# First loads reordered, and the first projection group computed in two contraction halves

## What was changed

The constants load is split: identity first, the other two blocks between the two weight halves, the rest before the third group. Tokens come in the order block 0, the 8 sample rows, block 1. The first weight group is loaded in two halves of the contraction. GpSimd issues most of its small loads after the first group has landed, and its state loads after the second. Tiles 4 to 7 of the tokens use banks 4 to 7; blocks 0 and 2 of all eight tiles are transposed before block 1. Five products of the identity with itself are added ahead of the transposes. The definitions of GpSimd's load helpers only move up and are cut from the diff. The first group runs four contraction steps for all four output tiles, then the parameter transpose and the norm sum, then the other four steps tile by tile. The epsilon comes from a memset.

```diff
+WARM = 5
...
 
 def make_jobs():
     a, v = JobList(), JobList()
-    for ft in range(KT):
+    for ft in range(4):
         a.add("xT", ft)
     v.add("mixw")
+    for ft in range(4, KT):
+        v.add("xT", ft)
     v.add("prm")
     v.add("norm", 0)
     v.add("prmD")
...
 
         @block.sync
         def _(eng):
-            eng.dma_start(K[:, 0:K_AFTER], consts[:, 0:K_AFTER]).then_inc(ld_k, 16)
-            for i, (t0, n) in enumerate(TOK):
+            eng.dma_start(ident, consts[:, 0:P]).then_inc(ld_k, 16)
+            for i in (0, 2, 1):
+                t0, n = TOK[i]
                 src = ins["x_prompt"][0, t0:t0 + n] if i < 2 else ins["x_sample"][:, 0]
                 eng.dma_start(xtok[0:n, i], src).then_inc(ld_x[i], 16)
 
...
                       [C_Z + 512 * g for g in range(2)] + [C_Q + 3 * D + 512 * g for g in range(2)])
 
             for g, c in enumerate(starts):
+                if g == 0:
+                    for half, landed in enumerate((w_first, w_slot[0])):
+                        eng.dma_start(W[:, 0, 2048 * half:2048 * half + 2048].rearrange("p (k c) -> p k c", k=4),
+                                      w_in[:, 4 * half:4 * half + 4, c:c + 512]).then_inc(landed, 16)
+                        if half == 0:
+                            eng.dma_start(K[:, P:K_AFTER], consts[:, P:K_AFTER]).then_inc(ld_ones, 16)
+                    continue
                 if g == 1:
+                    eng.wait_ge(ld_prm, 16 * 8)
+                if g == 2:
                     eng.dma_start(K[:, K_AFTER:K_N], consts[:, K_AFTER:K_N]).then_inc(ld_kr, 16)
-                    eng.wait_ge(ld_prm, 16 * 8)
                 if g >= 2:
                     eng.wait_ge(a_full, ja["proj", 4 * g - 5] + 1)
                 eng.dma_start(W[:, g % 2].rearrange("p (k c) -> p k c", k=KT), w_in[:, :, c:c + 512]
...
         def _(eng):
             eng.dma_start(dpair[0:KT], ins["d_skip"][0].rearrange("(f h) -> f h", h=2)).then_inc(ld_p, 16)
             eng.dma_start(crow[0:24], ins["state_conv"][0].rearrange("b k c -> (b k) c")).then_inc(ld_p, 16)
...
+            eng.wait_ge(w_slot[0], 16)
             eng.dma_start(wdt, w_in[:, :, C_DT:C_DT + H]).then_inc(ld_s, 16)
             eng.dma_start(dtb, ins["dt_bias"][0:1].to_broadcast([P, H])).then_inc(ld_s, 16)
             eng.dma_start(alog, ins["a_log"][0:1].to_broadcast([P, H])).then_inc(ld_s, 16)
...
             eng.dma_start(rb[:, 0:4], ins["b_router_group"][0:1].to_broadcast([P, 4])).then_inc(ld_r, 16)
             eng.dma_start(rb[:, 4:20], ins["b_router_expert"][0:1].rearrange("o g e -> o (g e)").to_broadcast([P, E])
                           ).then_inc(ld_r, 16)
-
+            eng.wait_ge(w_slot[1], 16)
             eng.dma_start(outs[6][0, :, 0:2], ins["state_conv"][0, :, 1:3]).then_inc(store, 16)
...
-            eng.wait_ge(w_slot[0], 16)
             for b in range(4):
                 s1_load(b)
 
...
                 eng.wait_ge(sq_done, (k + 1) * KT)
                 mm(ps[:, 0:T], ones, sq_end[:, KT - 1], start=False, stop=True).then_inc(a_full, jobs)
 
+            def turn_x(ft, i):
+                t0, n = TOK[i]
+                ps = bank[ja["xT", ft] if ft < 4 else 4 + jv["xT", ft] % 4]
+                return nc.tensor.transpose(ps[:, t0:t0 + n], xtok[0:n, i, ft * P:(ft + 1) * P], ident[0:n, 0:n])
+
             eng.wait_ge(ld_k, 16)
+            for _ in range(WARM):
+                mm(bank[7][:, 0:P], ident, ident, start=True, stop=True)
             eng.wait_ge(ld_mix, 16)
             nc.tensor.transpose(open_v("mixw")[:, 0:KT], mrow[0:KT], ident[0:KT, 0:KT]).then_inc(v_full, 1)
+            eng.wait_ge(v_took, jv["mixw"] + 1)
+            for i in (0, 2):
+                eng.wait_ge(ld_x[i], 16)
+                for ft in range(KT):
+                    turn_x(ft, i)
+            eng.wait_ge(ld_x[1], 16)
             for ft in range(KT):
-                ps = open_a("xT", ft)
-                for i, (t0, n) in enumerate(TOK):
-                    if ft == 0:
-                        eng.wait_ge(ld_x[i], 16)
-                    last = nc.tensor.transpose(ps[:, t0:t0 + n], xtok[0:n, i, ft * P:(ft + 1) * P], ident[0:n, 0:n])
-                last.then_inc(a_full, 1)
+                turn_x(ft, 1).then_inc(a_full if ft < 4 else v_full, 1)
+
             def proj_tile(slot, j, first, n_bank, group=None):
 
                 w = W[:, slot].rearrange("p (k c) -> p k c", k=KT)
                 bank_a(first + j)
                 ps = bank[(n_bank + j) % 4]
                 for k in range(KT):
-                    if group == 0 and j == 0:
-                        eng.wait_ge(raw_ready, k + 1)
                     if group == 1 and j == 0:
                         eng.wait_ge(norm_done, k + 1)
-                    x = RAW[:, k] if group == 0 else hT[:, k]
-                    last = mm(ps[:, 0:T], w[:, k, j * P:(j + 1) * P], x, start=(k == 0), stop=(k == KT - 1))
+                    last = mm(ps[:, 0:T], w[:, k, j * P:(j + 1) * P], hT[:, k], start=(k == 0), stop=(k == KT - 1))
                 last.then_inc(a_full, 1)
 
             def proj_group(g):
...
                 for j in range(4):
                     n = ja["proj", 4 * g]
                     proj_tile(g % 2, j, n, n, g)
-                    if g == 0 and j == 0:
-                        eng.wait_ge(ld_prm, 16 * 8)
-                        nc.tensor.transpose(open_v("prm")[:, 0:R_N], prow[0:R_N], ident[0:R_N, 0:R_N]).then_inc(v_full, 1)
-                    if g == 0 and j == 1:
-                        ps = open_v("norm", 0)
-                        eng.wait_ge(first_sum, KT - 1)
-                        mm(ps[:, 0:T], ones, sq[:, 0], start=True, stop=True).then_inc(v_full, 1)
-
-            proj_group(0)
+
+            def first_group():
+
+                w = W[:, 0].rearrange("p (k c) -> p k c", k=KT)
+                n = ja["proj", 0]
+                eng.wait_ge(w_first, 16)
+                for k in range(4):
+                    eng.wait_ge(raw_ready, k + 1)
+                    for j in range(4):
+                        if k == 0:
+                            bank_a(n + j)
+                        mm(bank[(n + j) % 4][:, 0:T], w[:, k, j * P:(j + 1) * P], RAW[:, k], start=(k == 0), stop=False)
+                eng.wait_ge(ld_prm, 16 * 8)
+                nc.tensor.transpose(open_v("prm")[:, 0:R_N], prow[0:R_N], ident[0:R_N, 0:R_N]).then_inc(v_full, 1)
+                ps = open_v("norm", 0)
+                eng.wait_ge(ld_ones, 16)
+                eng.wait_ge(first_sum, KT - 1)
+                mm(ps[:, 0:T], ones, sq[:, 0], start=True, stop=True).then_inc(v_full, 1)
+                eng.wait_ge(w_slot[0], 16)
+                for j in range(4):
+                    for k in range(4, KT):
+                        if j == 0:
+                            eng.wait_ge(raw_ready, k + 1)
+                        last = mm(bank[(n + j) % 4][:, 0:T], w[:, k, j * P:(j + 1) * P], RAW[:, k], start=False,
+                                  stop=(k == KT - 1))
+                    last.then_inc(a_full, 1)
+
+            first_group()
             eng.wait_ge(drow_ready, 1)
             nc.tensor.transpose(open_v("prmD")[:, 0:KT], drow[0:KT], ident[0:KT, 0:KT]).then_inc(v_full, 1)
             ps = open_v("cst")
...
             eng.dma_start(prow[R_FIN:R_FIN + 8], ins["final_norm_w"].rearrange("(c p) -> c p", p=P)).then_inc(ld_prm, 16)
             eng.dma_start(prow[R_LB:R_LB + 16], ins["lb_logits"].rearrange("r (c p) -> (r c) p", p=P)).then_inc(ld_prm, 16)
 
-            eng.wait_ge(table_in, 1)
+            eng.wait_ge(table_in, 2)
             activation(chips[:, 1:2], chips[:, 1:2], ACT.Sqrt)
 
             def root(k):
...
                 eng.wait_ge(sem_, count)
                 activation(to[:, c], xT[:, c], ACT.Square).then_inc(sq_done, 1)
 
+            for ft in range(4):
+                activation(xT[:, ft], full("xT", ft)[:, 0:T], ACT.Copy).then_inc(a_took, 1)
+            for ft in range(4, KT):
+                eng.wait_ge(v_full, jv["xT", ft] + 1)
+                activation(xT[:, ft], bank[4 + jv["xT", ft] % 4][:, 0:T], ACT.Copy).then_inc(v_took, 1)
             for ft in range(KT):
-                activation(xT[:, ft], full("xT", ft)[:, 0:T], ACT.Copy).then_inc(a_took, 1)
-            for ft in range(KT):
-                square(ft, a_took, ft + 1)
-            eng.wait_ge(ld_kr, 16)
+                square(ft, a_took if ft < 4 else v_took, ft + 1 if ft < 4 else jv["xT", ft] + 1)
             eng.wait_ge(v_full, jv["norm", 0] + 1)
             eng.wait_ge(v_took, jv["prm"] + 1)
             activation(rstd[:, 1], bank[4 + jv["norm", 0] % 4][:, 0:T], ACT.Sqrt, scale=1.0 / D, bias=eps).then_inc(v_took, 1)
...
                 nc.vector.reciprocal(rtok[0:NS, k, 2:3], ps[0:NS, 2:3]).then_inc(rtok_ready, 1)
                 return nc.vector.reciprocal(rtok[:, k, 0:2], ps[:, 0:2])
 
+            nc.vector.memset(eps, EPS).then_inc(table_in, 1)
```

(26 more changed lines are left out.)

## The computation

```python
h = rmsnorm(x, W['norm_mix_w'][i])
mix, conv_new, ssm_new, hg_new = token_mixer(h, ...)     # begins with proj = h @ w_in
x = x + mix
x = x + hier_moe(rmsnorm(x, W['norm_ffn_w'][i]), ...)    # 16 experts
gate = sigmoid(rmsnorm(x, W['norm_ple_w'][i]) @ W['w_ple_gate'][i])
x = x + gate * (p[i] @ W['w_ple_proj'][i])
y = rmsnorm(x, W['final_norm_w'])
```

## Baseline

| | |
|---|---|
| median of three | 650.61 us |
| span of the profiled execution | 645.5 us |
| TensorE (PE) busy | 597.3 us, 93% |
| VectorE (DVE) busy | 292.0 us, 45% |
| ScalarE (ACT) busy | 175.6 us, 27% |
| GpSimd (POOL) busy | 80.8 us, 13% |
| moved by DMA | 179.69 MB, mean 278 GB/s |
| chain that ended last | PE 71%, DMA 20%, DVE 4% |

### Its profile

How to read it: one execution, slowest core, us unless ns; L and a number is a source line. 1 busy time by engine, 2 the same in 40 slices (tenths; PEclk the granted TensorE clock), 3 DMA queues, 4 the chain that set the end, 5 groups by cost and what they waited for, 6 DMA issues and landing times.

```text
span 645.5 us, 9639 instructions
## 1 busy us (share of the span) xinstructions
PE 597.3 (93%) x3802; PEld 392.3 (61%) x3802; DVE 292.0 (45%) x943; ACT 175.6 (27%) x421; POOL 80.8 (13%) x101
## 2 busy tenths in 40 slices
PE   4999999999998999999999699999988887999996
PEld 2788888788587887788786333333332332334684
DVE  2388459568559999454211731100110101116574
ACT  3122427621543433636101411111110100100333
POOL 4200023321011112110000021121111101000000
PEclk9999999999999999999999889999998987989999
DMA  9833354999332776728998599999999999998001
GB/s 262 290 131 131 130 201 143 362 332 334 137 102 72 255 225 204 260 96 306 367 393 355 210 415 382 425 425 427 423 425 424 424 422 421 427 410 319 2 1 67
DMA packets 45705, 179.69 MB, mean 278 GB/s; under 512 B 3932, under 2 KB 12576, under 8 KB 37201
## 3 DMA queue, kind: packets, MB, share of 16 engines
q1 hardware_dynamic: 35136, 147.21, 58.4%
q0 software_dynamic: 10000, 30.67, 14.8%
q10 hardware_dynamic: 520, 1.15, 0.5%
HBM read 167.65 MB, written 17.39 MB: 287 GB/s over the span
## 4 chain that ended last, share of the span: by engine, by line
PE 71%; DMA 20%; DVE 4%; ACT 2%; issue 2%; SPq 1%; DVEq 0%; ACTq 0%
PE bank L919 26%; DMA arena<-in_w_exp_up 15%; PE bank L1380 12%; PE bank L1173 9%; PE bank L1418 6%; DMA arena<-in_w_in 5%; PE bank L1516 4%; DVE arena L1843 1%; PE bank L1391 1%; PE bank L1016 1%; PE bank L1131 1%; PE bank L1077 1%; PE bank L1471 1%; PE bank L950 1%; PE bank L1194 1%
## 5 line engine op out<-in xcount | busy, mean ns | idle before, releaser
L919 PE MATMUL bank<-hT,arena 128*128 128x264 f32 x768 | 175.3, 387 | 1.5 <-DMA arena<-in_w_in 1.5
L919 PEld LDWEIGHTS bank<-hT,arena 128*128 128x128 f32 x768 | 144.4, 190 | 27.4 <-issue 2.3
L1380 PE MATMUL bank<-arena,hT 128*64 128x512 f32 x512 | 123.5, 632 | 15.7 <-DMA arena<-in_w_exp_up 10.5
L1380 PEld LDWEIGHTS bank<-arena,hT 128*64 128x64 f32 x512 | 39.5, 145 | 91.0 <-issue 89.3
L1851 DVE SCALAR_TENSOR_TENSOR hT<-hT,sq,bank 128x256 f32<-128x256 f32 x16 | 7.7, 480 | 137.3 <-ACT hT L1766 137.3
L1843 DVE TENSOR_TENSOR arena<-arena 128x256 f32<-128x256 f32 (+7 forms) x146 | 60.4, 458 | 16.3 <-ACT arena L1658 9.9
L1418 PE MATMUL bank<-arena,sq 128*64 128x512 f32 x256 | 58.5, 598 | 0.9 <-ACT sq L1771 0.9
L1173 PE MATMUL bank<-arena 128*128 128x264 f32 x256 | 58.1, 387 | 1.3 <-issue 1.3
L1173 PEld LDWEIGHTS bank<-arena 128*128 128x128 f32 x256 | 48.3, 190 | 10.4 <-issue 2.3
L1766 ACT ACTIVATE hT<-bank 128x256 f32<-128x256 f32 x16 | 6.1, 383 | 141.8 <-PE bank L1380 141.8
L1588 ACT ACTIVATE arena<-bank 128x264 f32<-128x264 f32 x40 | 15.5, 389 | 105.3 <-PE bank L919 105.3
(11 more groups left out here) (313 smaller groups left out, 643.4 us busy)
## 6 DMA issues: line engine op xcount, KB each, us to landing
arena<-in_w_exp_down SPq DMA_DIRECT2D x16, 2048.0 KB, 19.4
arena<-in_w_exp_gate SPq DMA_DIRECT2D x15, 2048.0 KB, 22.5
arena<-in_w_exp_up SPq DMA_DIRECT2D x15, 2048.0 KB, 27.4
arena<-in_w_in SPq DMA_DIRECT2D x13, 2048.0 KB, 11.8
out<-arena POOLq DMA_DIRECT2D x18, 512.0 KB, 6.4
arena<-in_w_out SPq DMA_DIRECT2D x4, 2048.0 KB, 9.8
arena<-in_state_ssm POOLq DMA_DIRECT2D x8, 512.0 KB, 8.7
arena<-in_state_hgrn POOLq DMA_DIRECT2D x8, 512.0 KB, 4.8
```

What stands on the lines that cost most here:

```text
L919: last = mm(ps[:, 0:T], w[:, k, j * P:(j + 1) * P], x, start=(k == 0), stop=(k == KT - 1))
L1380: last = mm(bank[p][r, :].rearrange("p (w f) -> p w f", w=2), xgT[:, p, k % 4, CAP * (k // 4):CAP * (k // 4) + CAP], gu[:, :, k, FF // 2 * ...
```

## A guess before measuring

The start was taken as bound by the first weight group's landing, with turned tokens close behind, and the expert stage by transfers. An earlier start, shorter first group and normalisation gave 6 to 9 us off: 643.5 us, between 640.0 and 647.0.

## On the chip

The kernel now needs 1.1% less time.

The changed kernel takes 642.55 us, the median of four (642.05 to 645.48), against 651.47 us (649.49 to 654.12) for the kernel before: 8.9 us between the medians. The ratio on record is 0.9888, that is 7.3 us less, with a 95% interval of 0.9848 to 0.9928 (4.7 to 9.9 us less). The profiled execution of the changed kernel took 642.05 us, with a span of 640.3 us.

What follows compares the result with a forecast made beforehand.

Steps and rivals of the forecast that it cites:

- Earlier start: Kernel start: first megabyte of weights and last scaled token tile at about 11 us, so the projection starts 6.5 us earlier.
- The last token tile: Kernel start: the second token half follows ScalarE's 0.39 us copies, so the last scaled tile is there at about 11 us.
- Small loads: Load queues at the start: most small loads leave the stretch that moved only 290 and 267 GB/s; no separate time given.
- First group's length: Projection's first group: stays 17.6 us if the first 16 records take 6.35 us, up to 2.7 us less at 3.57 us.
- 0.5 us given back: End of the projection's first group: the normalisation, now between the halves, gives back about 0.5 us.
- What follows shifts along: After the first group: the transfer-bound expert stage shifts along, because its first loads wait for mixer results.

## Review

### Why the prediction was right

It forecast 643.5 us (640 to 647), 7.1 us less than the 650.61 us of the kernel before; measured were 642.55 us. Its mechanism, an earlier first product behind an earlier landing of weights, is what the traces show. That the size came out so near is in part luck: several terms were off in opposite directions, 1.1 us hang on the moment at which the clock rose in one execution, and of the 8.9 us between the medians the traces show 7.4 us at the start; the other 1.5 us are no more than the interval of 4.7 to 9.9 us leaves open. Its terms were an earlier start (6.5 us), a shorter first group (0 to 2.7 us) and a shorter wait behind it (0.5 us); they add up to 7.0 to 9.7 us, not to the 6 to 9 us that it wrote.

**The main cause is that the first projection product starts at 11.41 us instead of 17.70 us, and that takes three parts of the change at once.** Two things used to end near 15 us or later: the tokens were turned by 14.7 us, and the weights of the whole group landed at 17.66 us, held up by GpSimd's small loads, most of which have rows of 64 bytes or less (with these delayed and nothing else changed, they landed by 14.68 us). The mark is the start of the projection's second group, 36.93 us before and 29.52 us after. In the changed kernel, with the first group made to wait for both weight halves, it comes 3.97 us later (33.49 us); with the small loads back at the start, 4.68 us; with the tokens turned tile by tile, and only after all blocks had landed, 4.40 us. These are 13.05 us together, for a gain of 7.41 us; at the first product itself they are 2.85, 4.26 and 4.25 us for a gain of 6.29 us. That is how a latest-of-several behaves: the other way round, delaying the small loads alone in the kernel before gave 3.54 us, since the weights then landed by 14.68 us while TensorE was busy with transposes until 14.66 us. The split of the constants load, which takes 192 KB from ahead of the first megabyte (by estimate 0.5 us at the 376 GB/s of that stretch), and the order of the token blocks were not tried by themselves.

- *Earlier start, 6.5 us forecast:* 6.29 us measured. The first megabyte was put at 11 us and landed at 11.37 us. But the rate that this was worked out with, 290 GB/s throughout, was wrong: it was 295 GB/s up to 8.2 us and 376 GB/s from there. The second token block was put at 7.3 us and its transposes began at 8.61 us. The two errors nearly cancel.
- *The last token tile, scaled by the norm weight, at 11 us as a second bound:* it was there at 11.74 us, but it bounds nothing, because the first products go through the contraction step by step and need the first scaled tile alone.
- *Small loads:* the prediction named GpSimd's delayed loads beside the bytes in the queue and gave them no term of their own. They are the costliest single part to put back (the first megabyte then lands at 15.62 us, although all else of the change is there).
- *First group's length, unchanged or up to 2.7 us shorter:* 17.60 us before, 16.48 us after, 1.12 us shorter, all of it in the first 32 records (8.79 us against 9.92 us). The prediction tied this term to how slow the first 16 records are, and that is what moved: the trace's clock record of the rise to 1.00 came 5.15 us after the first product before (at 22.85 us) and 2.87 us after it here (at 14.28 us). Up to it TensorE ran at about half speed (before: 12 records in the 5.15 us up to the rise, 24 in the 4.85 us behind it; here 7 in 2.87 us at a recorded 0.50), and half of the difference is 1.1 us. But without the five products of the identity the 32 records took 9.90 us, and in four other kernels with them 8.94 to 9.92 us. So this gain comes with the moment of the rise in the traced execution; that the five products bring any of it is not shown.
- *0.5 us given back because the norm is now computed between the halves:* nothing was. From the last product of the first group to the second group it is 1.63 us in both traces (35.30 to 36.93 us, 27.89 to 29.52 us), and VectorE waits for TensorE's last tile in both, 0.79 and 0.84 us.
- *What follows shifts along:* it does. In six variants of the two kernels, each with a part of the change undone or added, the time from the start of the second group to the end is 613.8 to 615.2 us, wherever in 30.72 to 34.20 us that start lies, so over this range no later wait swallows the gain. The profiles of the kernels before and after have 608.6 and 610.8 us there, so that the span fell by only 5.2 of the 7.4 us. The profile of the kernel before caught a short execution: its span is 645.5 us, and in two later executions beside the variants it was 651.5 and 649.1 us, which with the same second-group start leave 614.6 and 612.2 us, near the variants. Behind the mark the traces differ in a wait for weights that starts at 104 to 120 us (15.8 to 18.5 us long), in a gap before 325 us (0.9 to 3.7 us) and in where the stretches at a recorded clock of 0.50 lie, each 3.41 or 6.83 us long (by estimate 1.7 us lost per 3.41 us, half the length). One of these stretches is most of the 2.2 us: the fourth group of the projection, 16.09 us instead of 14.44 us, in a stretch in which the granted clock fell:

Windows of TensorE alone in the changed kernel (us, TensorE busy and records, granted clock, DMA share, GB/s):

```profile
11.40:12.40 1.00, 0.99 (x2) 0.50 1.04 385
...
14.40:15.40 1.00, 1.00 (x7) 1.00 1.05 389
...
62.20:66.00 3.80, 3.80 (x10) 0.57 0.86 328
66.00:70.00 4.00, 4.00 (x20) 1.00 0.00 2
```

The 0.57 is a mean: the trace's clock record reads 0.50 from 62.07 to 65.48 us and 1.00 on both sides of it. Ten records fall into these 3.80 us, and 20 into the next 4.00 us. Just before came 48 records of narrow products of 16 columns, with TensorE busy throughout (58.20 to 62.16 us); the kernel before has the same 48 records (65.61 to 69.57 us) and no such dip behind them. The dip falls on some executions and not on others: of the six variants, four have this group at 16.1 us and two at 14.4 us. Those two take 614.5 and 615.2 us from the mark to the end all the same, so this dip alone does not set the time there. With such differences behind the start, the whole time is a poor measure of a gain of 1%, and the start of the second group a better one.

### What to carry to other kernels

Ask of a start-up stretch which things must all be there before the first product, and when each is; a part alone then gains only down to the next latest, and parts that each look worth 4 us can be worth 7 us together. Order the loads by first use, cut the first large one so that work can begin on half of it, and keep loads with short rows out of the way until it has landed (back at the start, they put the first megabyte off by 4.25 us here). Judge a small gain at the start by a mark right behind it in the trace, check that what follows takes as long from there as before, and see what of it hangs on when the clock rises: here 6.29 us lie ahead of the first product, and 1.13 us come with the clock of one execution.

### What the runs showed of the hardware

- Short-row loads on another queue put the large one off by more than their bytes account for. With the small loads put back to the start of the changed kernel, GpSimd's queue took 43.6% of the engines' time for 0.15 MB from 8.2 to 11.4 us, the queue with tokens and weights took 60.8% and moved 0.49 MB in place of 1.20 MB, and the first megabyte landed at 15.62 us instead of 11.37 us. Three loads with rows of 16 to 64 bytes alone, 144 KB in all, put it off by 2.31 us (to 13.68 us), where their bytes are 0.4 us by estimate at the 379 GB/s that the changed kernel moved in that stretch. With rows of 512 bytes the same queue moved 1.00 MB for 47.5% of the engines' time in 7 us (kernel before, 19 to 26 us).
- In the changed kernel the granted clock is recorded as 0.50 from 10.87 to 14.28 us and as 1.00 from there to 62.07 us. TensorE had stood still from 9.70 us to the first product at 11.41 us. Of the projection's records, 7 fall into the 2.87 us at 0.50, and 29 into the 5.92 us behind them at 1.00. In the kernel before the row of the windows reads 1.00 at the start of the projection (17.70 to 22.85 us), yet the first 16 records take 397 ns each (6.35 us / 16) and the next 16 only 223 ns. Its trace has no clock record ahead of the rise at 22.85 us, and the row reads 1.00 there all the same. There the time of a record, and not the clock's row, shows the slow start.
